# Two-layer decoder trunk on one core: an early copy in the linear-attention levels, later remainders in the attention, and four output products opened together

## What was changed

Three edits. In the GLA levels ACT copies `pb0` at level 1 as before, but the first gate weight `w_ga0` is rounded at level 2 (it was at level 1, ahead of that copy), still ahead of the copy of `pb1`; DVE takes its remainder at level 2, and `w_ga1` stays at level 3. In the sparse attention DVE takes the remainders of the first merge weights `wg0` and `wu0` in the step n = 7, right behind the last normalised probabilities, and no longer at the end of n = 5. In the output projection the first four products (all four row tiles by the first 256 columns) are opened together: each takes its first six of eight parts of the contraction, behind `mT_lo` 6 and both parts of the weight, and then each its last two, behind `mT_lo` 8. The twelve other products are unchanged.

```diff
@@ -1185,7 +1185,29 @@
                     b = begin(f"mr{n}")
                     pe.wait_ge(sem("diag_ready"), n + 1)
                     end(mm(b[:, :], ones[:, :], cond_merge[n % 2], start=True, stop=True))
-            pe.wait_ge(sem("mT_lo_ready"), 8)
+            def first_rows():
+
+                hi, lo = hi_view("wo0", 8, 256), lo_view("wo0", 8, 256)
+                pe.wait_ge(sem("mT_lo_ready"), 6)
+                split_wait(pe, "wo0", "hi_split")
+                split_wait(pe, "wo0", "lo_split")
+                parts = []
+                for i in range(TT):
+                    parts.append(begin(f"wo{i}0"))
+                    for j in range(6):
+                        mm(parts[i][:, 0:256], mT_hi[:, j, tile_cols(i)], hi[:, j, :], start=(j == 0), stop=False)
+                        mm(parts[i][:, 0:256], mT_lo[:, j, tile_cols(i)], hi[:, j, :], start=False, stop=False)
+                        mm(parts[i][:, 0:256], mT_hi[:, j, tile_cols(i)], lo[:, j, :], start=False, stop=False)
+                pe.wait_ge(sem("mT_lo_ready"), 8)
+                for i in range(TT):
+                    for j in (6, 7):
+                        mm(parts[i][:, 0:256], mT_hi[:, j, tile_cols(i)], hi[:, j, :], start=False, stop=False)
+                        mm(parts[i][:, 0:256], mT_lo[:, j, tile_cols(i)], hi[:, j, :], start=False, stop=False)
+                        ins = mm(parts[i][:, 0:256], mT_hi[:, j, tile_cols(i)], lo[:, j, :], start=False, stop=(j == 7))
+                    end(ins)
+
+            first_rows()
+
             def out_rows(i, q):
 
                 b = begin(f"wo{i}{q}")
@@ -1214,7 +1236,7 @@
                     ins = mm(b[:, 0:E], hT[:, j, tile_cols(i)], rw[:, j, :], start=(j == 0), stop=(j == 7))
                 end(ins)
 
-            for i, q in wo_order():
+            for i, q in wo_order()[TT:]:
                 out_rows(i, q)
             for i in range(3):
                 turn_h2(i)
@@ -1472,12 +1494,12 @@
                 else:
                     act.wait_ge(sem("products_done"), number["kd1"] + 1)
                 A(decay, arg[l % 2], ACT.Exp).then_inc(sem("E_ready"), 1)
+                if l == 1:
+                    keep_condition("pb0", cond[0])
+                if l in (2, 3):
+                    split_hi(f"w_ga{l - 2}")
                 if l == 2:
                     keep_condition("pb1", cond[1])
-                if l in (1, 3):
-                    split_hi(f"w_ga{l // 2}")
-                if l == 1:
-                    keep_condition("pb0", cond[0])
                 if l >= 4:
                     out_gate(l - 4)
             out_gate(3)
@@ -1947,8 +1969,8 @@
                 if 1 < l < 6:
                     level_arg(l + 1)
                 level_merge(l - 1)
-                if l in (1, 3):
-                    split_lo(f"w_ga{l // 2}")
+                if l in (2, 3):
+                    split_lo(f"w_ga{l - 2}")
             level_merge(6)
             level_merge(7)
             split_lo("w_qkc0")
@@ -2145,6 +2167,10 @@
                         dve.wait_ge(sem("L_ready"), e + 1)
                         v.tensor_reduce(nmax[:, h:h + 1], L[e % 2][:, 0:N], AX, ALU.max, negate=True
                                         ).then_inc(sem("nmax_ready"), 1)
+                if n == 7:
+                    dve.wait_ge(sem("lo_split"), splits.index("wg0"))
+                    split_lo("wg0")
+                    split_lo("wu0")
                 if n >= 0:
                     i, g = divmod(n, 2)
                     b = done(dve, f"ol{i}{g}")
@@ -2154,10 +2180,6 @@
                                   ).then_inc(sem("ol_ready"), 1)
                 if n in range(1, 6):
                     further_columns(n + 2)
-                if n == 5:
-                    dve.wait_ge(sem("lo_split"), splits.index("wg0"))
-                    split_lo("wg0")
-                    split_lo("wu0")
 
 
             dve.wait_ge(sem("oTB_ready"), 4)
```

## The computation

```python
def _hybrid_mixer(h, w_in, ...):
    (qa, ka, va, ga, a_lr, cq, ckv, k_idx, w_idx,
     qc, kc, vc, ic, fc, oc, gates) = jnp.split(h @ w_in, split_points, axis=-1)
    # A: chunked gated linear attention (GLA)
    oa = _gla(qa, ka, va, log_a)                  # scores, state and decay
    ya = (_head_rms(oa, gla_norm) * jax.nn.silu(ga)) @ w_up_a
    # B: sparse attention, top-k keys, softmax
    ob = _dsa(_rms(cq, dsa_norm_q), _rms(ckv, dsa_norm_kv), k_idx, w_idx, ...)
    yb = ob @ w_up_b
    # C: chunkwise mLSTM
    yc = (_head_rms(o_c, mlstm_norm) * jax.nn.sigmoid(oc)) @ w_up_c
    g_a, g_b, g_c = jnp.split(jax.nn.sigmoid(gates), 3, axis=-1)
    return (g_a * ya + g_b * yb + g_c * yc) @ w_o
...
mod = silu(c) @ ada_w[l] + ada_b[l]               # (b1, s1, g1, b2, s2, g2)
x = x + g1 * Mixer(RMSNorm(x) * (1 + s1) + b1)
x = x + g2 * MoE(RMSNorm(x) * (1 + s2) + b2)      # 64 experts, top 6, one shared
```

## Where the time went without the edit

| what | value |
|---|---|
| median of 3 runs | 1429.77 us |
| lowest and highest | 1423.1 and 1432.97 us |
| the profiled execution's own time, its span | 1432.45 us, 1430.5 us |
| busy PE, weight loads, DVE, ACT, POOL | 92%, 71%, 73%, 54%, 30% |
| chain that ended last, by engine | PE 64%, DMA 15%, DVE 8%, issue 5%, ACT 4%, POOL 2% |
| granted TensorE clock, mean | 0.966 |

### Its profile

One profiled execution on the slowest core, in us unless ns is written; L12 is line 12 of the kernel. 1 busy time (PEld: TensorE's weight loads), 2 busy tenths in 40 slices (PEclk: granted clock), 3 DMA queues, 4 the chain that ended last, 5 costly groups with the idle time before them and its releaser, 6 DMA issues.

```text
span 1430.5 us, 19413 instructions
## 1 busy us (share of the span) xinstructions
PE 1321.7 (92%) x6398; PEld 1012.6 (71%) x6398; DVE 1040.6 (73%) x1301; ACT 776.2 (54%) x953; POOL 430.0 (30%) x321
## 2 busy tenths in 40 slices
PE   4896999999998799998997999999999999999986
PEld 2695789566554468888965888788888878887842
DVE  1547695669997735444487988898989989998927
ACT  3622341443234452221315888788888888888811
POOL 1200010012420000000001665566656666665610
PEclk9998999989999999999998999999999999999998
DMA  8224312003227052224317999999999999999856
GB/s 298 89 94 147 118 60 82 30 15 104 85 68 259 16 176 89 88 91 146 137 62 261 370 388 390 370 396 373 358 362 372 365 338 354 359 355 353 310 215 251
DMA packets 126617, 314.57 MB, mean 220 GB/s; under 512 B 24229, under 2 KB 61418, under 8 KB 118122
## 3 DMA queue, kind: packets, MB, share of 16 engines
q1 hardware_dynamic: 108282, 288.73, 55.8%
q0 software_dynamic: 18288, 25.21, 4.9%
HBM read 316.49 MB, written 38.80 MB: 248 GB/s over the span
## 4 chain that ended last, share of the span: by engine, by line
PE 64%; DMA 15%; DVE 8%; issue 5%; ACT 4%; POOL 2%; SPq 1%; POOLq 0%; DVEq 0%; ACTq 0%
PE bank L911 16%; PE bank L1306 9%; PE bank L916 8%; PE bank L1334 7%; DMA arena<-h_dram,tok_of 7%; PE bank L1310 5%; DMA ring<-in_exp_w_up 4%; PE bank L1293 3%; DMA ring<-in_w_in 2%; DVE arena L2118 2%; PE bank L1231 2%; PE bank L1375 1%; POOL tok_of L793 1%; DMA arena<-in_ada_w 1%; DVE top L2117 1%
## 5 line engine op out<-in xcount | busy, mean ns | idle before, releaser
L2372 DVE TENSOR_TENSOR ring_parts<-ring,arena_parts 128x2048 fp32r<-128x2048 f32 x186 | 422.9, 2289 | 59.5 <-ACT arena_parts L1698 57.7
L1698 ACT ACTIVATE arena_parts<-ring 128x2048 fp32r<-128x2048 f32 x186 | 355.4, 1931 | 39.0 <-DMA ring<-in_exp_w_up 36.6
L1306 PE MATMUL bank<-arena_parts,oTA_parts 128*128 128x512 f32 x496 | 200.0, 403 | 2.5 <-DVE oTC_parts L2388 1.5
L1306 PE MATMUL bank<-arena_parts,oTC_parts 128*128 128x512 f32 x496 | 194.5, 392 | 0.0
L1334 PE MATMUL bank<-arena_parts,oTB_parts 128*128 128x512 f32 x496 | 161.3, 407 | 5.1 <-DVE ring_parts L2372 5.1
L806 POOL DMA_INDIRECT y_dram<-arena,row_of x62 | 95.8, 1546 | 184.9 <-ACT arena L1725 181.4
L781 POOL DMA_INDIRECT arena<-h_dram,tok_of x61 | 133.2, 2184 | 54.5 <-POOL tok_of L793 51.0
L911 PE MATMUL bank<-hT_parts,ring_parts 128*128 128x512 f32 x344 | 141.7, 412 | 2.2 <-DVE arena L2060 1.8
L911 PE MATMUL bank<-x_parts,ring_parts 128*128 128x512 f32 x344 | 136.3, 396 | 0.0
L1418 ACT ACTIVATE ring_parts<-ring 128x2048 fp32r<-128x2048 f32 (+1 forms) x38 | 64.8, 1710 | 129.4 <-DMA ring<-in_w_in 82.0
L1310 PE MATMUL bank<-ring_parts,oTA_parts 128*128 128x512 f32 x496 | 133.5, 391 | 0.0
(11 more groups left out here) (420 smaller groups left out, 2214.7 us busy)
## 6 DMA issues: line engine op xcount, KB each, us to landing
ring<-in_exp_w_gate SPq DMA_DIRECT2D x124, 512.0 KB
ring<-in_exp_w_up SPq DMA_DIRECT2D x124, 512.0 KB
ring<-in_exp_w_down SPq DMA_DIRECT2D x62, 1024.0 KB
ring<-in_w_in SPq DMA_DIRECT2D x25, 1024.0 KB, 5.5
ring<-in_ada_w SPq DMA_DIRECT2D x16, 1024.0 KB, 5.7
arena<-in_ada_w SPq DMA_DIRECT2D x4, 2048.0 KB, 16.7
x<-in_x SPq DMA_DIRECT2D x2, 2048.0 KB, 12.4
ring<-in_w_o SPq DMA_DIRECT2D x4, 1024.0 KB, 5.1
```

Source lines behind the costliest of these rows:

```text
L1306: mm(out_gu, t[c][:, tile_cols(4 * k + j)], hi[:, :, j, :], start=(k == 0 and j == 0 and x_ == 0), stop=False)
L1698: A(w_hi[c][k], w_raw[c][k], ACT.Copy).then_inc(sem("gu_hi_ready" if k < 2 else "down_hi_ready"), 1)
L2372: v.tensor_tensor(w_lo[c][k], w_raw[c][k], w_hi[c][k].bitcast(F32), ALU.subtract).then_inc(sem("gu_lo_ready" if k < 2 else "down_lo_ready" ...
```

## On the chip

New time over old: 0.9863, so faster.

The changed kernel took 1410.24 us (median of 4 runs, 1398.77 to 1417.59), against 1429.16 us (4 runs) of the kernel before: the ratio is 0.9863, with a 95% interval of 0.9826 to 0.9900. The profiled execution took 1417.59 us with a span of 1415.7 us, which makes it the slowest of the four; its mean granted clock is 0.966, as before.

A forecast was written before the change was run, and what follows sets the result against it. The prediction saw three stages where PE stands idle while the chain of waits runs through another engine. Gains of 11.5, 3.9 and 6.5 us should add to 22 us of 1429.8, giving 1408 us, range 1399 to 1417.

The forecast's parts named there:

- the first term: GLA levels: copying pb0 ahead of the first gate weight's rounding removes PE's 9.83 us wait; gain 11.5 us.
- the other two: Attention: remainders moved behind the last probabilities, 3.9 us; output projection: four products cover PE's wait, 6.5 us.
- The reason given for it: GLA levels: PE waits 9.83 us for ACT's copy of pb0, because the second score product takes its bank.
- What ends the first gate product: GLA levels: after rounding at 120.9, DVE's merge up to 3 us, remainder 2.3, last third 2; end near 127.
- The second gate weight came earlier: GLA levels: pb1, and so the second gate weight's load, also comes earlier; no separate size given.
- The slower way that the prediction named: GLA levels and output projection: held rounding delays pb1's copy and third exponential, evictions bunch behind DVE's remainders; 1436 us.
- moves with it: Behind the attention: the next merge weight's load waits for the attention's end and moves with it, in the 3.9 us.
- The rows that the forecast named: Output projection: PE waits 4.28 us for mT's last two remainders; sixteen matmuls take 3.78 us, later ones 2.08.
- The step that the gains simply add to the end: Whole kernel: downstream loads are released by products, so the three gains should add to 22 us of 1429.8.

## Looking back

### Why the prediction was right in its sum, and where its steps missed

The forecast was 1408 us by 22 us of gains in three places; the median fell by 18.9 us, to 1410.24. In the profiled executions the three stages gained 10.7, 4.2 and 7.1 us, 22.0 in all. That this sum was met is in part luck: the first term came out 0.8 us smaller than forecast, the other two 0.3 and 0.6 us larger, and the account of the first one left out two of its causes.

**The main cause, the GLA levels: 10.7 us shorter (forecast 11.5).** ACT runs its program in order, and before the change it stood 16.61 us at the rounding of a gate weight that was still being loaded, with a copy of 0.58 us out of PSUM behind it (of `pb0`, a product of the conditioning vector). PE needed that copy's bank for the second score product and stood 9.83 us. The Trainium skill says the same of the engine: "ACT/DVE are strict FIFO" (TensorE: Matmul & The Clock Gate, "Architectural detail: the array is 16× 32×32, not 1× 128×128"), and this trace agrees, with a copy whose product had ended at 108.9 and that ran at 120.81, right behind the rounding:

```profile
120.81 0.58 ACT L1406 ACTIVATE arena<-bank 128x512 f32<-128x512 f32 x1
```

With this edit alone the kernel took 1417.39 us against 1428.5, a ratio of 0.9928 (0.9900 to 0.9955), and the stage, from the end of pb0's product to the end of the GLA scores, 47.1 us instead of 58.8. In three more kernels that left the levels as they were it took 59.1 to 59.6.

**The reason given for it was incomplete.** The prediction named one wait for the time before the weight lands, the copy's bank. Two more things stood in the way of the next level's scores (level 2): that level's exponential, behind the rounding on ACT, and the weight's remainder, on DVE ahead of that level's multiplications. With the copy first, but the rounding right behind it, ahead of that exponential, and the remainder where it was, the stage was only 3.8 us shorter. There the exponential ended at 119.84, DVE worked on the remainder until 121.22, and the level-2 scores began at 122.48, after a wait of 7.13 us. With rounding and remainder moved as in the change, but the copy still behind the rounding, the stage was 1.4 us shorter. PE still waited 10.63 us for the bank, and what went were the 1.42 us that it had stood behind the remainder on DVE. Only all three moves together, copy, rounding and remainder, gave 10.7 us, and 11.6 with this edit alone; the remainder was not moved by itself, so its share there is not shown. PE then also stays at the higher clock: from the end of pb0's product to the first gate product the granted clock was 0.79 before and 1.00 after, as these windows show (bounds and length in us, busy us of PE, weight loads, DVE, ACT and POOL, then the clock, the DMA share and GB/s). The kernel before:

```profile
108.91:133.19 24.28, 13.03 (x125) 10.48 (x125) 14.07 (x27) 4.99 (x5) 0.00 (x0) 0.79 0.47 154
```

The changed kernel:

```profile
106.92:120.45 13.53, 10.87 (x125) 8.09 (x125) 12.40 (x27) 3.71 (x4) 0.00 (x0) 1.00 0.87 283
```

**What ends the first gate product was mis-sized.** The forecast let DVE's merge (up to 3 us), the remainder (2.3) and the last third of the product (2) follow the rounding's end at 120.9. That makes 128.2 us at the most, and not the 127 that it stated. The rounding ended at 120.30 and DVE was free: the remainder began as the rounding ended (120.33) and was done at 122.6, before PE had finished the two thirds that need only the rounded weight. The product ended 5.9 us behind the rounding, at 126.17, by PE's own work. Of the 12.7 us by which it ended earlier, 2.0 had come ahead of pb0's product, where no edit acts (that product ended at 106.0 to 109.0 us in the eight kernels). The second gate weight came earlier, as forecast: its rounding began at 122.16 instead of 134.92. The slower way that the prediction named, both waits larger behind the held rounding and the bunched evictions, did not come: from the start of the first gate product to the end of the scores PE had no wait, nor had it any among the output products.

**The attention: 4.2 us (forecast 3.9).** Moving the remainders of the first merge weights behind the last normalisation took 4.2 us from the last attention steps, in the full change and with this edit alone (25.2 to 21.0 us). The time of that kernel, 1423.71 us, a ratio of 0.9967 (0.9931 to 1.0002), does not show the gain by itself. The forecast that the next merge weight's load "moves with it" held with the edit alone: from that normalisation to the eighth merge step it took 135.4 us, and 135.0 before. In the one profiled execution of the full change it held only in part, and the stretch took 139.3 us: the attention products behind the normalisation were slower (eight matmuls took 4.43 us instead of 3.45), so the load began 17.4 us behind it instead of 16.1, it then took 14.73 us instead of 13.24, and the first gate product's sixteen matmuls took 5.49 instead of 3.89. Why stays open; whether the full change's other executions lost it too, no trace shows.

**The output projection: 7.1 us (forecast 6.5).** Six eighths of four products, 9.0 us of matmuls (638.03 to 647.06), cover the 4.28 us wait for the last remainders, and the slow restart goes. With the same four products opened behind the full wait the stage, from the eighth merge step to the end of the output products, took 70.0 us again, against 63.3 with the edit alone and 70.4 before. The rows that the forecast named, the wait of 4.28 us and sixteen matmuls in 3.78 us instead of 2.08, make 6.0 us; its 6.5 had no row for the rest. The slow start went on: the last third of the first product took 1.91 us instead of 1.12, and the sixteen matmuls behind it 2.33 instead of 2.08, which brings the sum to 7.0.

**The sum.** Alone, the edits gave ratios of 0.9928, 0.9967 and 0.9931, whose product, 0.9827, lies at the lower end of the measured interval of 0.9826 to 0.9900; the full change measured 0.9863. The step that the gains simply add to the end did not hold for the profiled execution, the slowest of the four, whose span shrank by 14.8 us. There 7.2 us were lost on balance in stages that no edit touches: 4.3 between the attention and the eighth merge step, 3.2 up to the mLSTM and in it, 1.5 in the router, 0.8 behind it, less 2.0 before pb0's product ended and 0.6 elsewhere. The losses up to the mLSTM, in it and in the router are within what kernels with the same instructions there showed (87.7, 84.3 and 26.5 us came up in them too); the 139.3 us were seen once, against 135.0 to 136.4 in the other seven.

### What to carry to other kernels

Look in an engine's program for a short read-out of a PSUM bank that stands behind work on data still being loaded: the stop shows as another engine's wait for a bank, and both the read-out and whatever the next round needs, on every engine, have to go ahead of the work on that load. Work that is needed late belongs behind the last result that the critical engine waits for. Where the last pieces of an operand come late, open several products on the pieces that are there, as many as cover the wait.

### What the runs showed of the hardware

Stages with the same instructions differed by more than the smallest edit is worth. The mLSTM stage took 82.6 to 87.6 us in eight profiled executions, and the router's stage 20.8 to 26.5. The granted clock goes with it. The mLSTM stage took 82.7 us at a mean clock of 0.92 with the GLA edit alone, and 87.6 us at 0.88 with only the copy put first. The router's stage had 123 matmuls both times, and took 24.97 us at 0.79 and 20.84 us at 1.00. Both times PE paused 1.35 us in it, and sixteen matmuls behind the pause took 1.97 us. The rows behind these, with the GLA edit alone:

```profile
696.54 1.85 PE L1205 MATMUL bank<-ident,arena 128*128 128x128 f32 x8
698.18 6.93 PE L1214 MATMUL bank<-ring,hT 128*128 128x64 f32 x32
```

and with only the copy put first:

```profile
706.25 1.16 PE L1205 MATMUL bank<-ident,arena 128*128 128x128 f32 x8
707.24 3.68 PE L1214 MATMUL bank<-ring,hT 128*128 128x64 f32 x32
```

The same forty matmuls took 8.6 us in one execution and 4.7 us in the other. So which pauses are followed by the lower of the two levels (1.2 and not 2.4 GHz, a granted clock of 0.50, as in the first 3.78 us of the output projection before) varies from one execution to the next. The Trainium skill calls the number of slow matmuls at a start "run-variable" (TensorE: Matmul & The Clock Gate, "What's actually happening"), and these traces agree: with the attention edit alone the sixteen were slow too (2.94 us). So a change of 4 us is read from its stage here, and not from the total.
